# Sample rows of the second expert table in four column strips on TensorE, with the prompt's projection tiles between them, and a sample gate of its own

### Which function is being tuned?

```python
h = x + concat(o_gla, o_moba) @ w_out
c = rmsnorm(h, g_ffn)
# expert layer: 8 retrieval heads choose 16 of 16384 experts each, 128 per token
hid = gelu(c . u_tab[experts])                # one row of 2048 of the first table per expert
h = h + (softmax_weight * hid) @ v_tab[experts]   # one row of 2048 of the second table
h = h + sigmoid(h @ w_ple_gate) * (p @ w_ple_proj)   # the gate (2048x2048), the projection (256x2048)
y = rmsnorm(h, g_final)
```

### Which lines change?

PE takes all 32 sample rows. A sample row's four blocks of 512 columns go to four column strips of the array (32 columns each, by `tile_position`) and to four partition groups of one PSUM bank, where they had gone to 32 columns and four banks one after the other. The sum of the sample stays in that layout (four blocks of 512 features by 32 tokens): the residual is put into the same bank first, and the sample's projection, gate, sigmoid, norm and store are made there. For its gate PE multiplies `hsT` with the gate's weights in their own row order, 16 steps of 4 strips, for which SP loads the 16 MB once more (`w_plen`). The 16 gate tiles now cover the 256 prompt columns alone. The second prompt block is transposed back after sample row 259, the projection tiles run after rows 260 and 262, and the 16 gate tiles lie between the remaining rows: after tile j come `V_AFTER[j]` rows and the sum of squares of tile j-2, which has moved from DVE to ACT and PE. SP loads gate tiles into three slots, the first ahead of the sample rows.

The diff, cut to its core (index changes, new semaphores and most removed lines are left out):

```diff
+V_AFTER = (1, 2, 1, 2, 1, 3, 3, 3, 3, 2, 2, 0, 0, 0, 0, 0)
...
+        pnat = [wflat[:, 0:D], st[:, 0:D]]
+        wple = [wflat[:, D:2 * D], wflat[:, 0:D], st[:, 0:D]]
+        emb = big[:, 0:KT * T].rearrange("p (j n) -> p j n", n=T)
+        sub_ = subk[:, :, :].rearrange("p h k -> p (h k)")
+        gate = [sub_[:, i * T:(i + 1) * T] for i in range(2)]
+        sqr = [sub_[:, (2 + i) * T:(3 + i) * T] for i in range(2)]
...
+        hs, hsT, gates, junk = (prod[:, i * 512:(i + 1) * 512] for i in range(4))
...
+        wnat = uring + [cnat[:, 2, :]] + wple + [vring2[(NU - 5 + i) % VR] for i in range(5)]
...
-            sp.dma_start(wflat[:, 0:KT * PLE], A["w_pp"]).then_inc(ple_in, 16)
+            for k in range(2):
+                sp.dma_start(pnat[k], A["w_pp"][:, k, :]).then_inc(ple_in, 16)
+            sp.dma_start(gfins, A["g_fins"]).then_inc(ple_in, 16)
+            sp.dma_start(alike2, A["alike"]).then_inc(ple_in, 16)
+            for j in range(NPLE):
+                if j == 1:
+                    sp.wait_ge(emb_mm, NPLE + 1)
+                if j >= 3:
+                    sp.wait_ge(tile_mm, j - 2)
+                sp.dma_start(wple[j % 3], A["w_ple"][j, :, :]).then_inc(wple_in[j % 3], 16)
             sp.wait_ge(u_read, NU)
...
+            for kt in range(KT):
+                if kt == UR + 1:
+                    sp.wait_ge(tile_mm, NPLE)
+                if kt >= UR + 4:
+                    sp.wait_ge(pe_units, NU - 5 + kt - (UR + 4) + 1)
+                sp.dma_start(wnat[kt], A["w_plen"][kt, :, :]).then_inc(wnat_in[kt // 8], 16)
...
+                sp.dma_start(O["y"][:, 4 * q:4 * q + 4, :], emb[:, 4 * q:4 * q + 4, :]).then_inc(stored, 16)
+            sp.wait_ge(sample_step, YS_READY)
+            sp.dma_start(O["y_s"], hs).then_inc(stored, 16)
+            sp.wait_ge(stored, 80)
...
             def gather_v(j):
                 before = j - VR
-                if before in v_on_dve:
-                    pool.wait_ge(dve_units, v_on_dve.index(before) + 1)
-                elif before >= 0:
-                    pool.wait_ge(pe_units, v_on_pe.index(before) + 1)
+                if before >= 0:
+                    pool.wait_ge(pe_units, before + 1)
...
+            def diagonals(a, b):
+                for j in range(a, b):
+                    act.wait_ge(coef_done, j // UNITS + 1)
+                    if j >= 4:
+                        act.wait_ge(pe_units, j - 3)
+                    token, n = (ident, P) if j < 2 * P else (fold, TS)
+                    act.activation(diag[:, j % 4, 0:n], token[:, :], ACT.Copy, scale=coef[:, j:j + 1]).then_inc(diag_set, 1)
...
+            def embedding_out(a, b):
+                for j in range(a, b):
+                    act.wait_ge(emb_mm, j + 1)
+                    act.wait_ge(yt_mm, 1 if j < 8 else 2)
+                    act.activation(emb[:, j, :], ps[:, 1 + j % 3, 0:T], ACT.Copy).then_inc(emb_out, 1)
...
+            def square(j):
+                act.wait_ge(el_done, j + 1)
+                if j >= 2:
+                    act.wait_ge(ssq_mm, j - 1)
+                act.activation(sqr[j % 2], emb[:, j, :], ACT.Square).then_inc(sqr_done, 1)
...
+            for turn_ in range(turns - 2):
...
                 gelu(turn_)
...
+            diagonals(2 * P, 2 * P + 4)
+            natural_out(1)
+            diagonals(2 * P + 4, 2 * P + 8)
+            embedding_out(0, 8)
+            diagonals(2 * P + 8, 2 * P + 10)
+            embedding_out(8, NPLE)
+            act.wait_ge(emb_mm, NPLE + 1)
+            act.activation(embs, ps[:, 1 + NPLE % 3, :], ACT.Copy).then_inc(emb_out, 1)
+            diagonals(2 * P + 10, 2 * P + 12)
+            gelu(turns - 2)
+            done = 2 * P + 12
             for j in range(NPLE):
...
+                if j == 4:
+                    gelu(turns - 1)
+                act.wait_ge(tile_mm, j + 1)
+                if j >= 2:
+                    act.wait_ge(gate_done, j - 1)
+                act.activation(gate[j % 2], ps[:, 4 + j % 4, 0:T], ACT.Sigmoid).then_inc(sig_done, 1)
+                if j:
+                    square(j - 1)
+                diagonals(done, min(done + V_AFTER[j], NU))
+                done += V_AFTER[j]
+                if j == 11:
+                    act.wait_ge(pe_units, NU)
                     act.wait_ge(u_read, NU)
...
+                    act.activation(hs, ps[:, 0, :], ACT.Copy).then_inc(sample_step, 1)
+                if j == 13:
+                    act.wait_ge(sample_step, HST_MM)
+                    act.activation(hsT, ps[:, 1, :], ACT.Copy).then_inc(sample_step, 1)
+            square(NPLE - 1)
+            act.wait_ge(ssq_mm, NPLE)
+            act.activation(rstd[:, 0:T], ps[:, 3, 0:T], ACT.Sqrt, bias=epsc, scale=1.0 / D).then_inc(roots, 1)
+            act.wait_ge(sample_step, GATES_MM)
+            act.activation(gates, ps[:, 2, :], ACT.Sigmoid).then_inc(sample_step, 1)
+            act.wait_ge(sample_step, HS_NEW)
+            act.activation(junk, hs, ACT.Square, accum_out=ssum).then_inc(sample_step, 1)
+            act.wait_ge(sample_step, SS_MM)
+            act.activation(ssum, ps[:, 1, 0:1], ACT.Sqrt, bias=epsc, scale=1.0 / D).then_inc(sample_step, 1)
...
+            def embedding(a, b):
+                for j in range(a, b):
+                    if j >= 3:
+                        pe.wait_ge(emb_out, j - 2)
+                    for kt in range(2):
+                        mm = pe.matmul(ps[:, 1 + j % 3, 0:T], pnat[kt][:, j * P:(j + 1) * P], pleT[:, kt, 0:T], start=(kt == 0), stop=(kt == 1))
...
+            def sample_embedding():
+                pe.wait_ge(emb_out, NPLE - 2)
+                for kt in range(2):
+                    for c in range(4):
+                        mm = pe.matmul(ps[c * TS:(c + 1) * TS, 1 + NPLE % 3, :], pleT[:, kt, T:N], pnat[kt][:, c * 512:(c + 1) * 512],
+                                       start=(kt == 0), stop=(kt == 1), tile_position=(0, c * TS), skip_group_check=True)
+                mm.then_inc(emb_mm, 1)
...
+            def sample_residual():
+                pe.wait_ge(yt_out, 1)
+                for f in range(4):
+                    for c in range(4):
+                        pe.matmul(ps[c * TS:(c + 1) * TS, 0, f * P:(f + 1) * P], xT[:, 4 * c + f, T:N], ident[:, :],
+                                  start=(f == 0), stop=False, tile_position=(0, c * TS), skip_group_check=True)
...
+            def sample_rows(a, b):
+                for j in range(a, b):
+                    pe.wait_ge(diag_set, j + 1)
+                    pe.wait_ge(vt_in[j % VR], (j // VR + 1) * 16)
+                    for c in range(4):
+                        mm = pe.matmul(ps[c * TS:(c + 1) * TS, 0, :], diag[:, j % 4, 0:TS], vring2[j % VR][:, c * 512:(c + 1) * 512],
+                                       start=False, stop=(j == NU - 1), tile_position=(0, c * TS), skip_group_check=True)
+                    mm.then_inc(pe_units, 1)
...
+            def gate_tile(j):
+                pe.wait_ge(wple_in[j % 3], (j // 3 + 1) * 16)
+                if j >= 4:
+                    pe.wait_ge(sig_done, j - 3)
+                for kt in range(KT):
+                    mm = pe.matmul(ps[:, 4 + j % 4, 0:T], wple[j % 3][:, kt * P:(kt + 1) * P], xT[:, kt, 0:T], start=(kt == 0), stop=(kt == KT - 1))
+                mm.then_inc(tile_mm, 1)
...
+            def sum_square(j):
+                pe.wait_ge(sqr_done, j + 1)
+                pe.matmul(ps[:, 3, 0:T], ones[:, :], sqr[j % 2], start=(j == 0), stop=(j == NPLE - 1), skip_group_check=True).then_inc(ssq_mm, 1)
...
+            prompt_rows(0, P + UNITS)
+            back(0)
+            prompt_rows(P + UNITS, 2 * P)
+            sample_residual()
+            sample_rows(2 * P, 2 * P + 4)
+            back(1)
+            sample_rows(2 * P + 4, 2 * P + 5)
+            pe.wait_ge(ple_in, 16 * 5)
+            embedding(0, 8)
+            sample_rows(2 * P + 5, 2 * P + 7)
+            embedding(8, NPLE)
+            sample_embedding()
+            sample_rows(2 * P + 7, 2 * P + 9)
+            pe.wait_ge(yt_out, 2)
+            pe.wait_ge(emb_out, NPLE + 1)
+            done = 2 * P + 9
+            for j in range(NPLE):
+                gate_tile(j)
+                sample_rows(done, done + V_AFTER[j])
+                done += V_AFTER[j]
+                if j >= 2:
+                    sum_square(j - 2)
+                if j == 12:
+                    pe.wait_ge(sample_step, HS_OUT)
+                    for f in range(4):
+                        mm = pe.transpose(ps[:, 1, f * P:(f + 1) * P], hs[:, f * P:(f + 1) * P], ident[:, :])
+                    mm.then_inc(sample_step, 1)
+            sum_square(NPLE - 2)
+            sum_square(NPLE - 1)
+            pe.wait_ge(sample_step, HST_OUT)
+            for kt in range(KT):
+                if kt % 8 == 0:
+                    pe.wait_ge(wnat_in[kt // 8], 128)
...
+                    h_ = hsT[:, (kt % 4) * P + (kt // 4) * TS:(kt % 4) * P + (kt // 4 + 1) * TS]
```

(28 more changed lines are left out.)

### What did one profiled run look like?

One profiled execution on the slowest core, in us unless ns is written; L12 is line 12 of the kernel. 1 busy time (PEld: TensorE's weight loads), 2 busy tenths in 40 slices (PEclk: granted clock), 3 DMA queues, 4 the chain that ended last, 5 costly groups with the idle time before them and its releaser, 6 DMA issues.

```text
span 2731.4 us, 26155 instructions
## 1 busy us (share of the span) xinstructions
PE 2148.6 (79%) x8992; PEld 1216.6 (45%) x8992; DVE 1177.5 (43%) x2238; ACT 360.0 (13%) x742; POOL 699.8 (26%) x598
## 2 busy tenths in 40 slices
PE   8996888889787999377777777777777777766797
PEld 5775555556576777222222222232222222221375
DVE  2000011001284121877677667666555554456323
ACT  2000000011342001111111111111101111000110
POOL 0000000000000000754444455454344544444100
PEclk9998999999766999599999999999999999997899
DMA  4347989986421331999999999999999999999432
GB/s 163 130 184 286 363 347 349 354 327 231 164 78 58 138 119 55 376 422 422 421 421 421 421 421 421 421 421 422 421 421 421 419 422 422 420 421 379 188 128 92
DMA packets 139273, 854.31 MB, mean 313 GB/s; under 512 B 16321, under 2 KB 17026, under 8 KB 53810
## 3 DMA queue, kind: packets, MB, share of 16 engines
q0 software_dynamic: 85248, 612.41, 54.3%
q1 hardware_dynamic: 53362, 238.47, 23.1%
q10 hardware_dynamic: 576, 2.36, 0.2%
HBM read 843.74 MB, written 9.44 MB: 312 GB/s over the span
## 4 chain that ended last, share of the span: by engine, by line
DMA 43%; PE 42%; DVE 5%; issue 4%; SPq 3%; ACT 2%; POOL 1%; POOLq 0%; DVEq 0%; ACTq 0%
DMA big<-in_vt,big 22%; PE ps L689 18%; DMA aT<-in_vt,big 14%; PE ps L1023 8%; PE ps L782 6%; DMA big<-in_u,big 2%; PE ps L798 2%; PE ps L735 2%; DMA wring<-in_u,big 2%; DVE big L1343 1%; DMA subk<-in_v 1%; SPq L333 1%; SPq L325 1%; POOL big L465 1%; DMA big<-in_kT 1%
## 5 line engine op out<-in xcount | busy, mean ns | idle before, releaser
L1023 PE MATMUL ps<-big,wring 128*128 128x512 f32 (+1 forms) x1304 | 624.9, 625 | 264.7 <-DMA big<-in_vt,big 217.3
L1343 DVE CUSTOM_DVE_ANT_0 big<-big 128x2048 f32<-128x2048 f32 x206 | 472.2, 2292 | 324.1 <-DMA big<-in_u,big 314.0
L1023 PE MATMUL ps<-aT,wring 128*128 128x512 f32 (+1 forms) x856 | 405.2, 618 | 157.1 <-DMA aT<-in_vt,big 157.1
L1023 PEld LDWEIGHTS ps<-big,wring 128*128 128x128 f32 (+1 forms) x1304 | 238.2, 192 | 648.6 <-issue 479.4
L1023 PEld LDWEIGHTS ps<-aT,wring 128*128 128x128 f32 (+1 forms) x856 | 153.6, 189 | 407.8 <-issue 282.6
L455 POOL DMA_INDIRECT big<-in_u,big x206 | 241.3, 1171 | 330.3 <-DVE big L1325 253.6
L465 POOL DMA_INDIRECT big<-in_vt,big x174 | 209.7, 1205 | 429.0 <-PE ps L1023 380.3
L689 PE MATMUL ps<-aT,wring 128*128 128x288 f32 x1024 | 251.5, 409 | 3.2 <-DVE aT L1053 3.2
L1343 DVE CUSTOM_DVE_ANT_0 big<-wring,big 128x2048 f32<-128x2048 f32 x82 | 188.0, 2292 | 131.2 <-DMA wring<-in_u,big 127.5
L689 PEld LDWEIGHTS ps<-aT,wring 128*128 128x128 f32 x1024 | 196.1, 192 | 58.6 <-issue 4.0
L782 PE MATMUL ps<-aT,wring 128*128 128x288 f32 x768 | 207.3, 425 | 1.4 <-ACT big L524 1.4
(11 more groups left out here) (255 smaller groups left out, 1786.0 us busy)
## 6 DMA issues: line engine op xcount, KB each, us to landing
big<-in_kT SPq DMA_DIRECT2D x128, 512.0 KB, 6.1
wring<-in_w_in SPq DMA_DIRECT2D x48, 1024.0 KB, 6.5
big<-in_v SPq DMA_DIRECT2D x48, 512.0 KB, 6.2
wring<-in_v SPq DMA_DIRECT2D x32, 512.0 KB, 4.9
states<-in_v SPq DMA_DIRECT2D x32, 512.0 KB, 5.6
wring<-in_w_out SPq DMA_DIRECT2D x16, 1024.0 KB, 4.9
subk<-in_v SPq DMA_DIRECT2D x16, 512.0 KB, 6.8
wring<-in_w_pq SPq DMA_DIRECT2D x8, 1024.0 KB, 4.8
```

The source lines that it names most:

```text
L1023: mm = pe.matmul(ps[0:w, b0 + c, :], diag[:, x % 4, 0:w], vring2[j % VR][:, c * 512:(c + 1) * 512], start=(j % P == 0), stop=(j % P == P - ...
L1343: dve.tensor_tensor_reduce(prod, uring[j % UR], cnat[:, tile_of(j), :], 1.0, 0.0, ALU.mult, ALU.add, hid[:, j:j + 1]).then_inc(u_read, 1)
```

### How fast was the old version?

| | us |
|---|---|
| median of three runs | 2729.6 (2727.19 to 2733.78) |
| the profiled execution | 2732.97 |
| its span, from the first to the last instruction | 2731.4 |
| gathers of both tables, row phase | about 1090 to 2575 |
| PE busy over the span | 2148.6 (79%) |
| DVE, ACT, POOL busy | 1177.5, 360.0, 699.8 |

### What was expected?

A full-DMA stage, then a full-PE stage, bound the kernel; overlapping them brings the last gate tile to 2647, PE's end to 2678.7 and, with a 9.5 tail, the span to 2688.2 (43.2 less): about 2687 us, range 2674 to 2700.

### Faster or slower?

Faster: a run takes 1.4% less time than it did.

The change makes the kernel faster: 2691.9 us (median of four runs, 2688.92 to 2695.26) against 2729.96 for the kernel before beside them, a ratio of 0.986 with a 95% interval of 0.9845 to 0.9874. The forecast was 2687, between 2668 and 2714. The profiled execution took 2692.6 us, its span is 2691.0, and that of before was 2731.4: 40.4 us less where 43.2 were forecast.

What follows compares the result with a forecast made beforehand.

Steps and rivals of the forecast that it cites:

- The start of the gate tiles: PE after row 264 lands at 2480.5: first tile starts about 2483, projection costed at nothing, SP's extra bytes 3.3 us.
- The price of a gate tile: PE, 256 columns instead of 288: 6.9 us per tile by columns, bounds 6.9 and 7.76.
- The price of a sample row: PE, four column strips at the same time: 0.86 us per row, bounds 0.86 and 3.45, plus 0.26 per visit.
- rival C: Strips on PE run one after the other: a row costs 3.45 us, the time is 2760; chance 0.08.
- The wait for the last dot: Five tile loads (12.4 us) delay the last first-table row to 2525.9; PE stands 18 us, goes on at 2530.
- rival A: Sample rows starve PE between gate tiles: 3 us in each of six steps gives 2705; chance 0.17.
- From there to the last gate tile: PE from 2530: 13 tiles, 19 rows, sums of squares, transposes and a restart, together 117 us, ending at 2647.
- The sample gate: SP's w_plen blocks: first half ends at 2649, second at 2669.3; PE stands about 13 us, finishes at 2678.7.
- The end: After the second half of blocks: PE 6.9 + 2.5 for restart, then tail 9.5 including store; span ends at 2688.2.
- Rival D: The wait eats the whole gain: the last dot comes 40 us later still, time 2729; chance 0.04.

Runs made afterwards that it cites:

- both remedies: Changed kernel with sample-gate weight blocks spread between gate tiles and the first two products with a gate ahead of the last four dots: 2663.46 us, ratio 0.9758.

### Why was the prediction right, step by step?

- **The start of the gate tiles**: forecast about 2483, measured 2483.98. Of the 4.9 us by which row 256 came later, 1.0 was there when POOL issued the first gather (1090.92 before, 1091.92 after), a shift from an earlier stage; from there to row 256 it took 3.9 longer, where 3.3 were forecast for SP's extra bytes (2.7 to 4.3 longer in the other traces of changed kernels). The projection cost 1 us at most: by the pace of 4.97, row 264 was due at 2442.30 + 8 x 4.97 = 2482.1, and its matmuls take 0.88.
- **The price of a gate tile**: 6.9 taken, 6.91 measured. By columns was right, and the bound of 7.76 was not needed.
- **The price of a sample row**: 0.86 taken, 0.88 measured from start to start, 2.71 for three rows with a visit to the strips. In one strip a row takes 3.45. Of rival C the run with one strip shows the rows' part, 2737; the prediction's 2760 has 25 us more for the sample's gate steps, which this run left in their strips. The Trainium skill's page "TensorE: Matmul & The Clock Gate" (Part 3) gives 2.38 for three strips; no run here has three, and four give 3.45 / 0.88 = 3.9, so the row is cheaper than the 1.08 us estimated from that page.
- **The wait for the last dot**: forecast that the row lands at 2525.9 and PE goes on at 2530; measured 2527.65 for the dot and 2531.25. From row 256 the dot comes 12.53 us later than before (85.35 for 72.82), and five loads at 2.49 are 12.45; the loads held back show the same term (7.45 for three). The standstill itself was forecast at 18 us and is 12.99: the step that failed is PE's time before it. Row 267 waited 6.09 us for its gather, and row 268 ended at 2518.3, where 2512 was forecast. By the forecast's own prices it would even be 2508 (2483 + 3 x 6.9 + 4 x 0.86 + 3 x 0.26); what the other 4 us are it does not say. The forecast charges the tile loads to the last dot alone, but they delay the gathers of the second table too: with the loads from the fourth tile on held back, row 267 waits 2.08. That is rival A's wait, and that it cost nothing is luck, as it lay inside the wait for the last dot. Where that wait is gone it is on the path, 6.39 us with the first gates early and 6.08 with both remedies, where a later row's 3.90 joins it.
- **From there to the last gate tile**: 117 us forecast, 116.95 measured.
- **The sample gate**: the blocks' first half was forecast at 2649 and used at 2652.17, the second at 2669.3 and used at 2673.31. Of these 4.0 us, 1.2 are the earlier steps (last tile at 2648.2 for 2647). 1.4 are the stores of y, which the prediction costed at nothing because they end in time: it counted their time and not their bytes beside the blocks. The last 1.4 or so are the two ends of the transfer. With the stores held back, tile 15 and the 16 blocks take 46.0 us from the first issue to PE's use (2628.70 to 2674.68); at 2.49 each they are 42.3, so 3.7 go on starting and landing, where the prediction had 2.3, the surplus of a lone load. The windows show where: 128 GB/s in the first 2.3 us and 129 in the 2.6 ahead of the use, 420 in between. The five blocks that queue behind a wait which they do not need, as the prediction remarks, made 0.7 when they were moved, which is too little to read.
- **The end**: steps 8 to 15 were forecast at 9.4 and took some 9.8 us (2673.31 to 2683.1), the tail 9.5 and took 7.9. Together the misses leave 2691.0 for the forecast span of 2688.2, some later and some earlier: that the sum is nearer than its terms is in part luck. Two of its sums are off by a little: 2729.6 - 43.2 is 2686.4 and not 2687, and the terms of its own range, with 4 each for restarts and tail, reach 2703 and not 2700.
- **Rival D** was excluded as argued: the last dot came 17.4 us later, not 40.

What the prediction did not see is what could be had: it took the two standstills, 13 to 18 us each, as given. Both were orders written by hand (DVE's last dots ahead of the first gates, SP's blocks behind the last tiles), and an order of a few lines on either took it away.

### What carries over to other kernels?

When two full stages are laid over each other, cost every load that comes with the moved work as a delay of the loads that are already there, by bytes (stores cost something too, here 1.4 of the 5.0 us that their bytes are worth), and then look for what is queued in order behind the delayed one: here one standstill of 13 us was four dots in DVE's order, and another SP's order of loads. Then compare stretches from a fixed event, such as the first sample row, rather than whole times: that made effects of 2 us readable, as far as two executions can show, where medians of four runs did not tell them apart. A wait that is hidden in a longer one comes back when the longer one is taken away, so remedies add up to a little less than their sum (25.1 for 13.8 and 13.2).

### What did the runs show of the hardware that was not expected?

Four column strips run almost fully at the same time in fp32: 0.88 us per row of four matmuls of 512 columns, against 3.45 in one strip. The prediction took this from 16 such matmuls of another stage; new is that it holds for single rows between gate tiles, and that a kernel which differs in the strip alone shows the other price.

Strip rows that come one by one behind longer waits ran at the lower granted clock. These are the windows of after around the first two sample rows, 1.07 us long behind 0.28 us of idle and 1.94 us long behind 3.89:

```profile
2442.30:2443.40 1.10, 1.06 (x8) 0.15 (x8) 0.00 (x0) 1.08 (x3) 0.80 (x2) 1.00 0.96 402
2447.20:2449.30 2.10, 1.94 (x8) 0.23 (x8) 0.00 (x0) 0.00 (x0) 0.57 (x1) 0.50 1.00 417
```

The clock was at 1.00 (2.4 GHz) for the one and at 0.50 (1.2 GHz) for the other. It cost nothing there, because PE waits for the next gather in any case. Behind the first standstill it cost about 2 us (8.60 and 1.22 in place of 7.07 and 0.70), and behind the second 2.7 (9.8 us for steps 8 to 15 at a granted clock of 0.72, where steps 0 to 7 took 7.1 at 1.00).

Stores beside loads are not served alike: 2.1 MB of stores issued into seven blocks in flight landed after 18.0 us and delayed the blocks by 1.4, while alone they landed after 4.0. Gathers beside tile loads behaved otherwise and lost the whole 2.49 us per load. What makes the difference was not settled.
